# Delta rule's prologue reordered: sums of squares between two clamps, one tanh ahead of the exponentials, keys turned back one projection sooner, GpSimd's refills later

## The edit

It reorders instructions of the prologue and removes four filler matmuls. VectorE reduces the squares between the two clamps of the decay and zeroes part of `inv_t` earlier; its second `z_silu` moves to the end of its list. TensorE turns the normalised keys and queries back before projection (3, 1), makes the key products and turns `mk` before the second half of that projection, and the two calls of `spin` (two 128x512 matmuls each) go. ScalarE copies the summed rows and takes the first tanh before the two exponentials of the decay, and takes the high part of slot 3 after the keys are turned back and the second tanh after `mt`. GpSimd waits for `init_g` and does `grow_pool` before the refills of slots 3 and 2, not after them. The order of the loads on SyncE is unchanged.

```diff
--- before.py
+++ after.py
@@ -1522,7 +1522,10 @@
 
     def gates_rows_act(act):
         act.wait_ge(z_["pe"], 3)
+        act.wait_ge(e_["cums"], 1)
         act.activation(cum_all[:], acc[:].rearrange("p a (c k) -> p (a c) k", c=4), ACT.Copy).then_inc(z_["act"], 1)
+
+    def gates_grown_act(act):
         act.activation(grown_all[:], acc[:].rearrange("p a (h t k) -> p (a h) t k", h=2, t=NT)[:, :, 1, :],
                        ACT.Exp).then_inc(z_["act"], 1)
 
@@ -1784,6 +1787,8 @@
         if not is0(j):
             dve.wait_ge(e_["be"], j)
         dve.tensor_scalar(dec_l[:], dcum, 0.0, None, ALU.max)
+        if is0(j):
+            squares_dve(dve, 0)
         dve.tensor_scalar(dec_u[:], dcum, 0.0, None, ALU.min).then_inc(e_["dd"], 1)
 
     def norm_dve(dve, j):
@@ -1822,8 +1827,6 @@
         masked_dve(dve, 1).then_inc(e_["mk"], 1)
 
     def init_rows_dve(dve, j):
-        if is0(j):
-            dve.memset(inv_t[HALF:P, :, 0:HALF], 0.0)
         dve.wait_ge(e_["mk"], 2 * j + 1)
         for h_ in HALVES:
             last = dve.tensor_tensor(bm[h_, 0, :, 0:HALF].rearrange("p (e t) k -> p e t k", e=2), mk[h_, :, 0, :, h_],
@@ -2018,13 +2021,11 @@
         turn_pe(pe, 0)
         block_pe(pe, 3, 0)
         block_pe(pe, 2, 1)
+        back_pe(pe, 0)
         gdn_block(pe, 3, 1, 0, 0)
-        back_pe(pe, 0)
+        products_pe(pe, 0)
+        turn_m_pe(pe, 0)
         gdn_block(pe, 3, 1, 0, 1)
-        products_pe(pe, 0)
-        spin(pe, A[1], 2)
-        turn_m_pe(pe, 0)
-        spin(pe, A[1], 2)
         for i in range(PAIRS):
             pair_pe(pe, i)
 
@@ -2113,15 +2114,16 @@
         block_high_act(act, split, 1, 1, 0)
         for e in range(2):
             squares_act(act, 0, e)
-        decay_act(act, 0)
         gates_rows_act(act)
         z_tanh_act(act, 0, 0)
-        block_high_act(act, split, 3, 0, 0)
+        decay_act(act, 0)
+        gates_grown_act(act)
         block_mid_act(act, 2, 1, 0)
         back_act(act, 0)
-        z_tanh_act(act, 1, 0)
+        block_high_act(act, split, 3, 0, 0)
         block_high_act(act, split, 2, 1, 0)
         mt_act(act, 0)
+        z_tanh_act(act, 1, 0)
         block_high_act(act, split, 3, 1, 0)
         for i in range(PAIRS):
             pair_act(act, i)
@@ -2242,15 +2244,15 @@
         block_taps_dve(dve, 1, 1, 0)
         block_silu_dve(dve, 1, 1, 0)
         decay_dve(dve, 0)
-        gates_key_dve(dve)
-        squares_dve(dve, 0)
         z_silu_dve(dve, 0, 0)
         norm_dve(dve, 0)
-        z_silu_dve(dve, 1, 0)
+        gates_key_dve(dve)
+        dve.memset(inv_t[HALF:P, :, 0:HALF], 0.0)
         masked_keys_dve(dve, 0)
         init_rows_dve(dve, 0)
         init_dve(dve, 0)
         masked_queries_dve(dve, 0)
+        z_silu_dve(dve, 1, 0)
         for i in range(PAIRS):
             pair_dve(dve, i)
 
@@ -2308,10 +2310,10 @@
         block_low_pool(split, 1, 1, 0)
         root_pool(pool, 0)
         mask_pool(pool, 0)
+        pool.wait_ge(e_["init_g"], 1)
+        grow_pool(pool, 0)
         block_low_pool(split, 3, 0, 0)
         block_low_pool(split, 2, 1, 0)
-        pool.wait_ge(e_["init_g"], 1)
-        grow_pool(pool, 0)
         block_low_pool(split, 3, 1, 0)
         for i in range(PAIRS):
             pair_pool(pool, i)
```

## What the kernel has to compute

```python
q, k, v = silu(conv4(x @ w_q)), silu(conv4(x @ w_k)), silu(conv4(x @ w_v))
q, k    = l2norm(q) * 128 ** -0.5, l2norm(k)       # x * rsqrt(sum(x * x) + EPS)
cum     = cumsum(g)                                # g: the log decay, per head
L       = strict_lower((k @ k.T) * beta * exp(cum_i - cum_j))
inv     = inverse(I + L)                           # built up from small diagonal blocks
out     = ...                                      # uses inv, the carried state, q, v and silu(z)
```

## The kernel as it stood

| what | before |
| --- | --- |
| time, median of 3 runs | 1087.32 us |
| the profiled execution: time, span | 1086.66 us, 1084.9 us |
| mean granted TensorE clock | 0.991 |
| PE busy, share of the span | 1048.2 us, 97% |
| DVE, ACT, POOL busy | 665.4, 561.0, 414.0 us |
| chain that ended last: PE, POOL | 80%, 6% |
| prologue, last key product begins to first `level_x` | 694.86 to 702.39 us |

### One profiled run, no edit

The page is one execution under the profiler, slowest core; times in us unless marked ns, Lnnn a source line. Parts: engine busy times, 40 slices in busy tenths (PEclk is TensorE's granted clock), DMA queues, the critical chain, the costliest instruction groups (busy, mean ns, idle before and its releaser), DMA issues.

```text
span 1084.9 us, 21852 instructions
## 1 busy us (share of the span) xinstructions
PE 1048.2 (97%) x8226; PEld 957.7 (88%) x8226; DVE 665.4 (61%) x1074; ACT 561.0 (52%) x1022; POOL 414.0 (38%) x283
## 2 busy tenths in 40 slices
PE   9899999999999998899999999899999999999997
PEld 7799689999978998599999987799999899999996
DVE  4555766776675556767766755566676555544444
ACT  4455565555564666555555556444543355544443
POOL 1000234334342332233343363655654365534331
PEclk9999999999999999999999999999999999999999
DMA  8333466566544443365665543233313234436551
GB/s 302 134 116 128 147 206 190 175 211 182 183 138 142 148 145 107 102 216 174 209 182 184 157 145 108 98 98 118 99 60 106 90 122 155 153 114 221 185 182 52
DMA packets 46136, 162.27 MB, mean 150 GB/s; under 512 B 5248, under 2 KB 5504, under 8 KB 45952
## 3 DMA queue, kind: packets, MB, share of 16 engines
q1 hardware_dynamic: 44784, 156.78, 44.0%
q0 software_dynamic: 1296, 4.72, 1.4%
HBM read 160.43 MB, written 1.05 MB: 149 GB/s over the span
## 4 chain that ended last, share of the span: by engine, by line
PE 80%; POOL 6%; issue 6%; DVE 3%; ACT 3%; DMA 1%; DVEq 0%; POOLq 0%; SPq 0%; ACTq 0%
PE work L391 12%; PE work L393 12%; PE work L392 12%; PE work L1630 8%; PE acc L391 5%; PE acc L392 5%; PE acc L393 5%; PE work L2351 4%; POOL low L360 4%; PE work L2363 2%; PE acc L2363 2%; ACT high L349 1%; PE acc L1895 1%; PE acc L1881 1%; PE acc L1897 1%
## 5 line engine op out<-in xcount | busy, mean ns | idle before, releaser
L360 POOL TENSOR_TENSOR low<-raw,high 128x1024 fp32r<-128x1024 f32 x109 | 264.6, 2430 | 311.7 <-ACT high L349 311.7
L360 DVE TENSOR_TENSOR low<-raw,high 128x1024 fp32r<-128x1024 f32 (+3 forms) x183 | 272.9, 1498 | 163.9 <-ACT high L349 163.8
L349 ACT ACTIVATE high<-raw 128x1024 fp32r<-128x1024 f32 (+2 forms) x293 | 299.8, 1032 | 47.3 <-DMA raw<-in_w_out 23.8
L391 PE MATMUL work<-xh,high 128*128 128x256 f32 (+1 forms) x1032 | 291.4, 282 | 0.7 <-DVE low L360 0.7
L392 PE MATMUL work<-xl,high 128*128 128x256 f32 (+1 forms) x1032 | 288.6, 280 | 0.0
L393 PE MATMUL work<-xh,low 128*128 128x256 f32 (+1 forms) x1032 | 288.4, 279 | 0.0
L391 PEld LDWEIGHTS work<-xh,high 128*128 128x128 f32 (+1 forms) x1032 | 194.0, 188 | 7.6 <-issue 4.9
L392 PEld LDWEIGHTS work<-xl,high 128*128 128x128 f32 (+1 forms) x1032 | 194.1, 188 | 2.4 <-issue 0.7
L393 PEld LDWEIGHTS work<-xh,low 128*128 128x128 f32 (+1 forms) x1032 | 194.0, 188 | 0.2
L1149 POOL TENSOR_TENSOR h<-gelu,cv 128x256 f32<-128x256 f32 x44 | 48.8, 1108 | 200.5 <-ACT gelu L1069 106.7
L1630 PE MATMUL work<-xh,high 128*128 128x256 f32 x256 | 77.4, 303 | 2.2 <-DVE hn L1685 2.2
(11 more groups left out here) (386 smaller groups left out, 2217.3 us busy)
## 6 DMA issues: line engine op xcount, KB each, us to landing
raw<-in_w_ffn SPq DMA_DIRECT2D x132, 512.0 KB, 4.2
raw<-in_w_out SPq DMA_DIRECT2D x39, 512.0 KB, 4.2
raw<-in_w_diff SPq DMA_DIRECT2D x32, 512.0 KB, 4.3
raw<-in_w_att SPq DMA_DIRECT2D x32, 512.0 KB, 3.9
raw<-in_w_gdn SPq DMA_DIRECT2D x24, 512.0 KB, 3.7
raw<-in_w_mla SPq DMA_DIRECT2D x8, 512.0 KB, 3.6
raw<-in_w_gdnz SPq DMA_DIRECT2D x8, 512.0 KB, 3.7
raw<-in_w_mla SPq DMA_DIRECT2D x8, 384.0 KB, 3.0
```

The lines of the kernel that those rows point to most:

```text
L349: act.activation(high[k][:, 0:w], raw[k][:, 0:w], ACT.Copy).then_inc(high_done[k], 1)
L360: eng.tensor_tensor(low[k][:, 0:w], raw[k][:, 0:w], high[k][:, 0:w], ALU.subtract).then_inc(low_done[k], 1)
L391: pe.matmul(out, lhs[0], rhs[0], start=start, stop=False)
```

## Measured

About level: a run takes 0.4% more time than it did.

The changed kernel takes 1090.08 us (median of 20 runs, 1086.65 to 1092.64), the kernel before 1085.63 us (20 runs, 1082.62 to 1089.66). The ratio is 1.004, with a 95% interval of 1.0028 to 1.0051: 3.0 to 5.5 us slower.

What follows compares the result with a forecast made beforehand. TensorE was taken to bound the kernel; the first level near 705.5 against 702.39 meant 3.1 us lost, with nothing for the dropped fillers, giving 1090.4 us, with a range of 1086.0 to 1093.5 us.

Steps and rivals of the forecast that it cites:

- The front gets shorter: End of the prologue: roots near 684.6 instead of 686.26, key products done near 692.0, `init_g` near 694.2, 5 us sooner.
- The new chain: From `init_g` at 694.2 through low part, load, high part and `mt`: first level near 705.5, against 702.39.
- a load that lands one microsecond sooner with fewer neighbours: Load of slot 2, taken as 4.7 us: with fewer neighbours it might land one microsecond sooner.
- The dropped fillers give nothing, as they filled a wait.: TensorE at the end of the prologue: removing the filler matmuls gains nothing, as they filled a wait.
- a lower granted clock: After TensorE's long wait before the first level: might add a microsecond.
- the loss behind the late level: Rest of the pair after the first level: it shifts with the level, 3.1 us lost in all.
- The other side: If slot 2's load does not end ScalarE's wait: level near 695.5, 6.9 us sooner, kernel 1080.4 us.

## Review

### Why the prediction was right, and which term it left small

**The main cause.** The changed kernel takes 1090.08 us, the kernel before 1085.63 us, as its first level of the inverse starts 3.0 us later. The change moves GpSimd's low part of slot 3 behind `init_g` and the growth. SyncE's load of slot 2 is issued behind that of slot 3, which waits for this low part; ScalarE takes the high part of slot 2 ahead of `mt`; and the first level needs `mt`. With GpSimd's two refills put back early, and nothing else changed, the kernel took 1085.26 us beside 1085.79 us of the kernel before (ratio 0.9982 to 1.0011): the measured loss of 0.4% was gone.

**The front gets shorter.** Times of the changed kernel's trace are here moved by 0.97 us, so that the first decay difference on VectorE, ahead of the change, stands where it does in the trace before. Forecast: roots near 684.6, key products done near 692.0, `init_g` near 694.2. They came at 684.60, 692.1 and 694.18. This held, and it bought nothing, because `init_g` was not what the level waited for last. Part of it is clock: the kernel before ran 3.3 us of this work at a granted clock of 0.51, the changed kernel at 1.00.

The clamp of 2.63 us, which ended at 684.76, has these neighbours in the trace of the kernel before:

```profile
677.24 7.24 POOL L360 TENSOR_TENSOR low<-raw,high 128x1024 fp32r<-128x1024 f32 x3 [1.07 <-ACT high L349]
...
684.77 1.21 DVE L1771 TENSOR_REDUCE ssq<-sq 128x8 f32<-128x1024 f32 x1
```

The Trainium skill, SBUF — State Buffer, section "Who interferes with whom", says that such a clamp may need the ports that VectorE shares with GpSimd, that the one that comes second then stands still until the other's instruction ends, and that a reduction never contends for them. The trace agrees: the clamp ended just after GpSimd's run of three refills (677.24 plus 7.24 is 684.48), and in the changed kernel, which has the reduction in that place, the reduction took 1.22 us beside a refill, as against 1.21 us with GpSimd idle, and the clamp behind it 0.42 us.

**The new chain.** From the end of `init_g` I added 0.8 us for the growth, 2.4 for the low part, 0.4 to issue, 4.7 for the load, 1.0 for the high part, 0.6 for `mt` and 1.4 for VectorE, and had the level 3.1 us later. Each counted up to the start of the next, the trace has 0.81, 2.32, 0.38, 4.65, 0.96, 0.61 and 1.48 us, and the level 3.0 us later. With GpSimd's reordering as the only change to the kernel before, where `init_g` was not any sooner, the level came 7.9 us later and the kernel took 1093.03 us. I also allowed for a load that lands one microsecond sooner with fewer neighbours: it took 4.57 us in place of 4.71.

**"The dropped fillers give nothing, as they filled a wait."** The start of the level did not depend on them: with ten fillers put into the wait it came 24.49 us behind the first decay difference, without them 24.55. But the sentence behind it, that a lower granted clock "might add a microsecond" and a quicker load take one off, was too light: neither stood in the sum. In the wait of 10.46 us the granted clock fell to 0.50 (1.2 GHz) and 4.8 us of work ran at it, 1.3 us more of it than before. That accounts for 0.6 us in the traces. The ten fillers kept the clock at 1.00 and took the time from 1.0040 to 1.0022 of the kernel before, so the clock is worth about 2.0 us of the changed kernel's time; the intervals of these two ratios overlap, but the traces have 2.2 us for it, from the level to the roots of the last pair. The kernel before pays part of this too, with its 3.5 us at 0.52. Whether the four dropped ones would give any of it back is open, as the changed kernel was not run with them in their old place. The Trainium skill, TensorE: Matmul & The Clock Gate, section "What's actually happening", has the clock follow how busy the array has been; here it fell in an idle stretch and not in a filled one, which agrees.

**The size.** I forecast 3.1 us on top of 1087.32 us, the median of the three runs I had. Over 20 runs the kernel before takes 1085.63 us, and the loss is 4.45 us, with 3.0 to 5.5 us as its interval. That 1090.4 us came within 0.3 us of the 1090.08 measured is therefore luck: the start was 1.7 us too high and the step 1.35 us too small. The term that was mis-sized is the loss behind the late level, 0 in my sum and 0.6 us in the traces; 0.8 us more stays unattributed and lies inside the interval.

**The other side.** If the load had not ended ScalarE's wait, I had the level near 695.5, 6.9 us sooner than before, and the kernel at 1080.4 us. With `mt` taken ahead of the late high part the level did start 6.7 us sooner than in the kernel before, 9.7 us sooner than in the changed one, but the kernel took 1085.42 us, a ratio of 1.0006 (0.9993 to 1.0019), no faster than before. Most of the lead was spent in pair 0, where TensorE waited 2.79 and 2.77 us: VectorE waited for a tanh behind the same high part, and its two products that scale the keys then ran slowly beside GpSimd's bunched refills. My price for that case was too good: a lead at one point of a pipeline is not a lead at its end.

### What to carry to other kernels

Before a refill is put off, follow it past its own slot: to the load that waits for it, to the loads that stand behind that one in the same queue, and to the engine that takes a split in order ahead of something urgent. Here one refill that no one needed soon, put off behind another step, moved the load of another slot by some 4 us and cost more than the rest of the change could return. And put the start of a step at the later of its inputs: `init_g` came 5.1 us sooner, and the level moved with it only where `mt` came sooner too; even then the kernel was no faster than before (1.0006), as the next wait took the lead back.

### What the runs showed of the hardware that I had not expected

- VectorE's products of two on-chip tensors (128x256, fp32, both inputs outside the accumulators) took 1.12 and 2.55 us while GpSimd ran three refills end to end, and 0.41 and 0.42 us in the changed kernel's trace, where GpSimd was idle. The addition ahead of the roots, on only 128x8 elements, took 0.43 us beside a refill, against 0.17 us without one. That GpSimd's refills are the reason is read from their overlap in the traces; no run took them away alone.
- In the kernel before, the granted clock was 0.52 for 3.5 us from 703.7 on, after an idle stretch of only 1.70 us with filler matmuls ahead of it, and 0.51 for 3.3 us from 690.1 on, after one of 2.22 us. With ten fillers in the wait it stayed at 1.00 over an idle stretch of 1.80 us, so the length of the idle stretch alone does not say whether it falls. In the changed kernel it was 0.96 on average over the first 5.5 us of an idle stretch and 0.50 over the rest.
- The costs of the parts do not add: GpSimd's part alone 1.0076, all other parts together 0.9997, both 1.0040. GpSimd's part hangs the load on `init_g`, and the others make `init_g` sooner.
